# Reordering the fillers of a matrix-memory scan: pooled tiles first, gating projection last

## What was changed

The fillers of the steps change places: d goes to steps 0 to 3, all of ya to step 4, su to steps 5 to 8; steps from 9 on stay. The order of all weight loads and bank assignments is worked out from the order of the work, so the loads of pooling's matrices now come before su's weights. The d tiles stand in the part of the arena that su is written to later; they no longer wait for a finished scan step, and the copies of su wait until ya has been computed.

```diff
-        def d_fm(g, h):
-            return FREED[g][1][:, h * 512:(h + 1) * 512]
+        d_fm = aview(2, "p (g t) -> p g t", g=4)
...
-        A_EV += [(st, i) for st, step in (("xp", 2), ("su", 2), ("d", 1), ("ya", 1), ("yc", 2)) for i in range(step - 1, 8, step)]
+        A_EV += [(st, i) for st, step in (("xp", 2), ("d", 1), ("ya", 1), ("su", 2), ("yc", 2)) for i in range(step - 1, 8, step)]
...
         for k in range(4):
-            FILL[k][0].append(("su", 2 * k))
-            FILL[k][1].append(("su", 2 * k + 1))
-            FILL[4 + k][0].append(("d", 2 * k))
-            FILL[4 + k][1].append(("d", 2 * k + 1))
+            FILL[k][0].append(("d", 2 * k))
+            FILL[k][1].append(("d", 2 * k + 1))
+            FILL[5 + k][0].append(("su", 2 * k))
+            FILL[5 + k][1].append(("su", 2 * k + 1))
         for t in range(NT):
-            FILL[8][t // 4].append(("ya", t))
+            FILL[4][t // 4].append(("ya", t))
...
-                mm(ps, wpool[:, i // 2, :], d_fm(i // 2, i % 2)).then_inc(p_ya.sem, 1)
+                mm(ps, wpool[:, i // 2, :], d_fm[:, i // 2, half(i % 2)]).then_inc(p_ya.sem, 1)
...
                 if st == "su" and i % 2:
+                    q.wait_ge(p_ya.at(l, 7))
                     copies(l, "su", p_su, fm(su_fm), (i,))
                 elif st == "d":
-                    q.wait_ge(p_nd.at(l, FREED[i // 2][0]))
-                    copies(l, "d", p_d, lambda i: d_fm(i // 2, i % 2), (i,))
+                    copies(l, "d", p_d, lambda i: d_fm[:, i // 2, half(i % 2)], (i,))
...
                     if st == "su" and i % 2 == 0:
+                        q.wait_ge(p_ya.at(l, 7))
                         copies(l, "su", p_su, fm(su_fm), (i,))
```

## The computation

```python
u   = rmsnorm(x, g_norm1) * (1 + sc1) + sh1
xp, su, sv, q, k, v, o_pre, gate_pre, br_pre = split(u @ w_in)
# branch A: centred means over windows 2/4/8/16, minus x, then a linear map per group
d   = stack([centred_mean(g, win) - g for g, win in zip(split(xp), (2, 4, 8, 16))])
y_a = einsum('btgc,gcd->btgd', d, w_pool) * pool_scale
# branch B: spatial gating over chunks of 128 positions
y_b = su * (W_s @ rmsnorm(sv) + b)
# branch C: bidirectional mLSTM scan over chunks, C <- decay * C + k^T v
y_c = sigmoid(o_pre) * headnorm(scan_forward(q, k, v) + scan_backward(q, k, v))
merged = sum_r sigmoid(br_pre[r]) * (y_r @ w_branch[r])
x = x + gt1 * (merged @ w_out)
x = x + gt2 * (relu(u2 @ w_ff1)**2 @ w_ff2)
```

## The kernel as it stood

| | before |
|---|---|
| time, median of 3 | 2324.43 us |
| profiled execution | 2329.4 us |
| its span, slowest core (8 cores: 2309.5 to 2327.8) | 2327.8 us |
| TensorE matmul busy | 2147.7 us, 92% |
| VectorE busy | 1004.6 us, 43% |
| ScalarE busy | 757.3 us, 33% |
| chain that ended last: TensorE, DMA | 81%, 11% |
| TensorE idle before matmuls of u_fm and weights, most by loads of w_in | 60.9 us, 29.0 us |
| TensorE idle before matmuls of arena and weights, most by loads of w_branch | 46.0 us, 34.5 us |

### Its profile

The page is one execution under the profiler, slowest core; times in us unless marked ns, Lnnn a source line. Parts: engine busy times, 40 slices in busy tenths (PEclk is TensorE's granted clock), DMA queues, the critical chain, the costliest instruction groups (busy, mean ns, idle before and its releaser), DMA issues.

```text
span 2327.8 us, 34957 instructions; the slowest of 8 cores (2309.5 to 2327.8 us)
## 1 busy us (share of the span) xinstructions
PE 2147.7 (92%) x12226; PEld 1056.8 (45%) x12452; DVE 1004.6 (43%) x2036; ACT 757.3 (33%) x1511; POOL 179.4 (8%) x220
## 2 busy tenths in 40 slices
PE   4897889999999889899999799999999989999998
PEld 4354434444445444344445444444444544444445
DVE  1386554420238666421125667442023866642113
ACT  1543312530134432532033452253013443253202
POOL 1000000111000000011100000011100000000000
PEclk8899989999999999999999999999999989999999
DMA  9637696699943845599963736469894374345431
GB/s 182 87 100 138 99 141 91 88 157 134 135 60 105 134 60 86 73 135 153 132 86 74 145 65 94 73 91 158 132 132 66 100 132 73 55 73 91 73 55 73
DMA packets 209833, 240.35 MB, mean 103 GB/s; under 512 B 12544, under 2 KB 189696, under 8 KB 209664
## 3 DMA queue, kind: packets, MB, share of 16 engines
q0 software_dynamic: 194944, 210.25, 60.2%
q1 hardware_dynamic: 14720, 27.85, 4.2%
HBM read 419.56 MB, written 12.65 MB: 186 GB/s over the span
## 4 chain that ended last, share of the span: by engine, by line
PE 81%; DMA 11%; DVE 3%; issue 3%; ACT 2%; DVEq 0%; POOL 0%; ACTq 0%; POOLq 0%
PE psum L594 81%; DMA s_wslot<-w_branch 6%; DMA s_wslot<-w_ada 4%; DVE s_C L1111 1%; ACT s_u_fm L886 1%; DVE s_ftile L1111 1%; DMA s_wslot<-w_in 1%; DVE s_x_fm L1114 0%; ACT s_Cd_bf L886 0%; ACT s_Cout L886 0%; ACT s_ftile L886 0%; DVE s_arena L1111 0%; ACT L886 0%; DVEq L92 0%; DVE s_arena L1118 0%
## 5 line engine op out<-in xcount | busy, mean ns | idle before, releaser
L594 PE MATMUL psum<-s_u_fm,s_wslot 128*128 128x512 bf16 x4239 | 998.2, 386 | 60.9 <-DMA s_wslot<-w_in 29.0
L594 PEld LDWEIGHTS psum<-s_u_fm,s_wslot 128*128 128x128 bf16 x4352 | 424.5, 99 | 554.1 <-issue 91.6
L594 PE MATMUL psum<-s_arena,s_wslot 128*128 128x512 bf16 x2249 | 538.4, 384 | 46.0 <-DMA s_wslot<-w_branch 34.5
L594 PEld LDWEIGHTS psum<-s_arena,s_wslot 128*128 128x128 bf16 x2304 | 225.3, 99 | 321.6 <-issue 61.1
L1114 DVE SCALAR_TENSOR_TENSOR s_x_fm<-psum,s_modfm,s_x_fm 128x512 f32<-128x512 f32 x128 | 95.9, 749 | 424.8 <-PE psum L594 424.7
L886 ACT ACTIVATE s_ftile<-psum 128x512 f32<-128x512 f32 x224 | 133.6, 597 | 429.2 <-PE psum L594 425.2
L886 ACT ACTIVATE s_tmpb<-psum 128x512 bf16<-128x512 f32 x256 | 152.0, 595 | 281.3 <-PE psum L594 280.1
L594 PE MATMUL psum<-s_wslot,s_u_fm 128*128 128x512 bf16 x996 | 229.2, 379 | 1.5
L886 ACT ACTIVATE s_ftile<-s_x_fm 128x512 bf16<-128x512 f32 x108 | 64.3, 621 | 322.9 <-DVE s_x_fm L1114 322.9
L886 ACT ACTIVATE s_arena<-psum 128x512 bf16<-128x512 f32 (+1 forms) x148 | 86.6, 594 | 205.4 <-PE psum L594 205.1
L594 PEld LDWEIGHTS psum<-s_wslot,s_u_fm 128*128 128x128 bf16 x1024 | 98.2, 98 | 108.3
(11 more groups left out here) (129 smaller groups left out, 1690.7 us busy)
## 6 DMA issues: line engine op xcount, KB each, us to landing
s_wslot<-w_ff POOLq DMA_DIRECT2D x56, 1024.0 KB, 11.2
s_wslot<-w_in POOLq DMA_DIRECT2D x52, 1024.0 KB, 12.7
s_wslot<-w_ada POOLq DMA_DIRECT2D x48, 1024.0 KB, 13.9
s_wslot<-w_branch POOLq DMA_DIRECT2D x12, 1024.0 KB, 13.7
s_wslot<-poolm POOLq DMA_DIRECT2D x12, 832.0 KB, 6.5
s_cin<-cinit SPq DMA_DIRECT2D x32, 258.0 KB, 6.8
c_out<-s_Cout SPq DMA_DIRECT2D x32, 258.0 KB, 5.8
s_wslot<-w_out POOLq DMA_DIRECT2D x8, 1024.0 KB, 12.2
```

Source lines behind the costliest of these rows:

```text
L594: return t_.matmul(out, lhsT=lhsT, rhs=rhs, start=start, stop=stop)
```

## On the chip

The kernel now needs 0.62% less time.

The changed kernel takes 2310.33 us (median of 19 runs), the kernel before 2324.07 us (19 runs beside it); the ratio is 0.9938, 95% interval 0.9923 to 0.9953, so about 14 us or 0.6% faster. Of the 14 runs that count, 12 lie between 2302.1 and 2310.9 us, and two at 2325.7 and 2327.8 us; the profiled execution is the first of these two. The median of the 14 is 2305.8 us, against 2324.0 us for the 17 of the kernel before that count: 18 us by medians, where the ratio, in which the two late runs weigh more, says 14.

The account below looks back on a forecast made before the run. Where the change acts, weight loads were taken to bound the kernel. Per layer, 9.5 us gained less 0 to 6 for step 5 was taken as 5.5, over four layers 22 us, giving 2302 us, range 2286 to 2319.

Parts of the forecast that it names:

- Both waits of step 9 vanish, with their low clock: Step 9, layer 1: gate and branch weight waits of 3.44 and 3.00 us should vanish; with low clock, 9.5 us per layer.
- Steps 0 to 4 take what steps 4 to 8 took: Scan steps with moved fillers: 0 to 4, with pooling, still about 19.4 us; 5 to 8, with gating projection, about 16.6.
- A wait of up to 3.4 us at step 5: Step 5: projection weights take the slot the fifth pooled tile frees, so step 9's wait recurs, up to 3.4 us.
- thinner traffic: Early scan steps: traffic of the scan's states is thinner there, so less than the worst wait and low clock was expected.
- Up to 2.7 us of low clock behind it, in two tiles: Step 5: the gating projection's first two tiles run at a low clock, costing up to 2.7 us.
- The gain lies in this stretch: Scan steps 0 to 9: the reordered fillers and loads gain 5.5 us per layer, 22 us over four layers.
- the prediction's own sum: Per layer: 9.5 us gained, less 6 at worst or 0 at best for step 5's wait and low clock; 5.5 taken.
- The cold-projection rival (2350 us): Steps 5 to 8: all eight projection tiles at lowered clock, 13 us per layer beside the wait; about 2350 us; slower: 0.07.

## Looking back

### Why the prediction was right, and where its terms were off

The prediction said: the kernel waits at step 9 of the scan for two weight blocks; with the gating projection in steps 5 to 8 both waits go, and one wait for the projection's own weights comes at step 5; 22 us won, 2302 us. Measured were 2310.33 us (ratio 0.9938, about 14 us won); of the 14 runs that count 12 took 2302.1 to 2310.9 us, and by medians (2324.0 and 2305.8) 18 us were won. The direction and the mechanism were right, the size of the new wait was not, and that the total still came out near is in part luck.

The main cause: the two waits of step 9 are gone, and part of what they cost came back as a wait at step 5. That they were the prize is shown by the old kernel with these waits alone taken away, its first three pairs multiplying by a block that is always there: 2291.5 us against 2322.8, about 31 us. That the give-back is due to the order of the loads, not of the work, is shown by the changed kernel with the projection's weights loaded ahead of pooling's matrices again: 2294.14 us, about 29 us won. The change as it stands has both orders and keeps 14 to 18 us of these 29.

Point by point:

- *Both waits of step 9 vanish, with their low clock.* Right: on core 6, the slowest before, the first pair of layer 1 went from 7.9 us (771.75 to 779.64) behind a 3.44 us wait to 2.6 us behind none.
- *Steps 0 to 4 take what steps 4 to 8 took.* Right but for the end: the four steps with pooled tiles took 12.3 us at either place (748.93 to 761.25 before, 722.95 to 735.20 after). The dropped wait for finished scan steps and the tiles' new place made no difference that shows.
- *A wait of up to 3.4 us at step 5.* This is the step that failed, by size: it was 8.35 us on that core in that layer, and 3.4 to 8.4 us over the layers on the later core of each pair of neighbours, with which the kernel ends. Two things were missed. The old tile stood behind the read-out matmuls of its step, and the new one ahead of them, so TensorE comes for the weights 16.7 us after the pooled stage began and not 19.4: 2.7 us more of waiting. And the block landed later, 25.05 us after that point and not 22.8, though the prediction expected thinner traffic: 2.2 us more. It was issued no later (7.5 us after that point, 7.7 before) but took 17.6 us from issue to use, not 15.1; why is open. Together 4.9 us, the difference between 3.44 and 8.35.
- *Up to 2.7 us of low clock behind it, in two tiles.* About right: on core 6 it was 1.6 us in layer 1 (one tile of 3.48 against 1.89 us), and about 2.5 and 2.0 us in layers 2 and 3, where a second tile was slow too (2.71 and 2.18 us). The price of the whole step-5 wait in the kernel's time is less than its sum: with the projection's first four tiles on a resident block the kernel took 2296 us, 5 to 15 us less than 12 of the changed kernel's 14 runs, since on core 6 in two layers a wait of 4 to 5 us returned before the branch weights.
- *The gain lies in this stretch* (taken from the scan's first matmul to the first matmul of the chunk mixing, behind ten pairs). Only in part, and here lies the luck. By the prediction's own sum (9.5 us won, less the wait, less the low clock) core 6 should have won nothing in layer 1 with a wait of 8.35 us, and it won nothing up to the end of the first pair (47.7 us against 47.3). Over the four layers the stretch gave 8.2 of the 23.7 us by which this core's span fell; most of the rest came later in the layers, where the change has no work. In the profiles the wait for the second branch block fell on this core from 7.4, 5.9 and 4.2 us (layers 1 to 3) to 5.5, 3.3 and 1.9. On cores 3, 4 and 7, whose step-5 waits are short, the stretch itself gave 27 to 29 us, as the work's order is worth.
- *The cold-projection rival (2350 us)*, eight tiles of the projection at the low clock, did not occur: outside the stretch at 0.81 of full clock told below, at most two tiles per layer ran slow.

Why later waits fell can be argued from the cores of the profiles, and was not isolated. Counted from each core's own start, in layer 1 of the changed kernel cores 2 and 5 began the scan 18.3 and 16.1 us after their neighbours and waited 3.6 and 3.5 us for that second branch block; cores 0 and 6 were 5.0 and 5.2 us behind and waited 5.6 and 5.5. Before, the late cores were 3.9 to 6.6 us behind in that layer and waited 6.2 to 7.4. The profiles of the three kernels of the experiments agree: two cores 13.4 and 14.3 us behind waited 3.1 and 3.5 us, the late cores 4.3 to 7.5 us behind waited 4.4 to 7.6. Neighbours that are out of step seem to load faster, and a step-5 wait that strikes one of the two harder may drive them apart. No run changed the distance alone.

The Trainium skill, HBM Reference, section Specifications (TRN2), says that the two cores of a pair share one memory stack, with about 716 GB/s for both. That the loads here differ within the pairs 0 and 1, 2 and 3, 4 and 5, 6 and 7 is in keeping with that; no run here measured what a core gets when its neighbour is quiet.

What stays open is the profiled run's layer 0 on cores 0 and 1: a granted clock of 0.81 from 205 to 250 us, between the levels of 1.2 and 2.4 GHz, while cores 2 to 7 had 1.00 in the same window. Core 0 took 596.5 us from the first layer's scan to the second's, 20 us more than before (576.3), and by its core spans the other run above 2320 us has a core 1 of 2326.2 us at a clock of 0.960. The Trainium skill, TensorE: Matmul & The Clock Gate, section "Seeing it yourself", tells of a limiter at 13/16 that holds a whole die; the trace agrees with the level (0.81) and not with the whole die, as cores 2 and 3 ran at 1.00. It is not peculiar to the change: one run of the kernel before, at 2346.6 us, has its cores 0 and 1 at a mean clock of 0.956 and 0.955 and the other six at 0.965 to 0.970. Whether the change makes it likelier isn't settled.

### What to carry to other kernels

When work is reordered and the loads follow the order of first use, price both orders: here the work's order was worth about 29 us, and the load order that it pulled along cost about 12 of it. For a wait that moves, measure two points in the old trace, when the data lands and when the engine comes for it, and place both anew: the position within a step (ahead of or behind the read-out) cost 2.7 us, the later landing 2.2. Where a wait hangs on a row of loads, taking it away shows the next load in the row, so its price is less than its length. And read a moved wait on the core that ends last: on core 6 the waits of step 9 that went (25.9 us over the four layers) came back whole at step 5 (27.5), on its neighbour by less than half (26.5 and 11.1); more than half of core 6's gain, 13.2 of 23.7 us, was matmuls that ran shorter (2134.5 us of busy time for the same matmuls, 2147.7 before).

### What the runs showed of the hardware

One block of 1 MB, issued 7.5 us into the scan on every core, was used 17.6 us later on core 6 and 11.5 us later on its neighbour, core 7, in the same layer of the same run. And TensorE's clock fell with no wait for a load: in the old kernel without the waits of step 9 the first gate tile took 3.62 us instead of 1.89 (granted clock 0.50, the 1.2 GHz level). Ahead of it stood a step of thin work with idle times of 0.18 to 0.20 us between its matmuls, and then idle times of 1.22 and 0.40 us. The same thin step without these two did not do it: in the changed kernel with a resident block at step 5 the first projection tile behind it ran at 1.89 us (granted clock 1.00, 2.4 GHz). Nor did one idle time of 1.17 us behind the dense projection: in the same run the tile after it took 1.89 us too.
